# Ones set by memset, matmuls ahead of the first norm, own semaphores for two small loads, and a later clearing of two tables

**Trace summary.** The page is one execution under the profiler, slowest core; times in us unless marked ns, Lnnn a source line. Parts: engine busy times, 40 slices in busy tenths (PEclk is TensorE's granted clock), DMA queues, the critical chain, the costliest instruction groups (busy, mean ns, idle before and its releaser), DMA issues.

```text
span 2126.6 us, 52497 instructions
## 1 busy us (share of the span) xinstructions
PE 2049.3 (96%) x24075; PEld 1486.0 (70%) x24075; DVE 720.1 (34%) x1555; ACT 412.5 (19%) x864; POOL 78.0 (4%) x112
## 2 busy tenths in 40 slices
PE   6999999999999999999999999999999999999987
PEld 4766667767999986766667766666666866666655
DVE  4353455453777555443454533000000000000214
ACT  2412442211000013312442112111101110111112
POOL 1000000000000001000000001000000000000101
PEclk9999999999999999999999999999999999999998
DMA  8212222233433434212222233999999999999960
GB/s 343 100 62 81 89 82 73 101 119 119 139 139 139 149 138 165 100 61 84 90 92 82 82 133 137 410 411 385 409 380 367 417 369 413 379 390 396 392 255 25
DMA packets 68131, 441.09 MB, mean 207 GB/s; under 512 B 8160, under 2 KB 10464, under 8 KB 24000
## 3 DMA queue, kind: packets, MB, share of 16 engines
q1 hardware_dynamic: 59936, 408.58, 50.0%
q0 software_dynamic: 7280, 28.36, 3.6%
q10 hardware_dynamic: 688, 0.72, 0.1%
HBM read 419.96 MB, written 17.67 MB: 206 GB/s over the span
## 4 chain that ended last, share of the span: by engine, by line
PE 91%; DVE 5%; ACT 1%; issue 1%; DMA 1%; POOL 0%; DVEq 0%; SPq 0%; ACTq 0%; POOLq 0%
PE PJ L684 28%; PE Q L1289 18%; PE Q L1201 7%; PE Q L1320 7%; PE PJ L1201 5%; PE Q L1321 4%; PE Q L1290 4%; PE PJ L803 3%; PE Q L696 2%; PE Q L709 1%; PE Q L691 1%; PE Q L965 1%; PE PJ L1298 1%; PE Q L980 1%; PE Q L782 1%
## 5 line engine op out<-in xcount | busy, mean ns | idle before, releaser
L684 PE MATMUL PJ<-u,ring 128*128 128x320 f32 x2112 | 599.1, 439 | 12.3 <-ACT mix L1560 7.8
L684 PEld LDWEIGHTS PJ<-u,ring 128*128 128x128 f32 x2112 | 399.4, 192 | 185.6 <-issue 21.5
L1289 PE MATMUL Q<-ring,mix 128*32 128x256 f32 (+1 forms) x4224 | 290.5, 361 | 1.2 <-ACT mix L1785 0.9
L1290 PE MATMUL Q<-mix 128*32 128x256 f32 (+1 forms) x1344 | 281.0, 362 | 0.0
L2548 DVE TENSOR_TENSOR mix<-mix,Q 128x256 f32<-128x256 f32 (+1 forms) x72 | 28.7, 398 | 665.7 <-PE Q L1290 659.5
L1289 PEld LDWEIGHTS Q<-ring,mix 128*32 128x32 f32 x4224 | 173.9, 110 | 70.0 <-issue 6.9
L1290 PE MATMUL Q<-ring,mix 128*32 128x256 f32 (+1 forms) x960 | 198.0, 361 | 0.0
L1289 PE MATMUL Q<-mix 128*32 128x256 f32 (+1 forms) x2688 | 189.6, 363 | 0.2 <-issue 0.2
L1290 PEld LDWEIGHTS Q<-mix 128*32 128x32 f32 x1344 | 142.9, 109 | 8.8 <-issue 0.6
L1289 PEld LDWEIGHTS Q<-mix 128*32 128x32 f32 x2688 | 106.7, 109 | 56.1 <-issue 5.1
L1320 PE MATMUL Q<-mix 128*32 128x256 f32 x1728 | 129.9, 379 | 0.0
(11 more groups left out here) (499 smaller groups left out, 2616.1 us busy)
## 6 DMA issues: line engine op xcount, KB each, us to landing
ring<-in_slabs_dram SPq DMA_DIRECT2D x122, 1024.0 KB, 4.9
ring<-in_xslabs_dram SPq DMA_DIRECT2D x110, 1024.0 KB, 10.9
mix<-in_xslabs_dram SPq DMA_DIRECT2D x106, 1024.0 KB, 10.9
ring<-in_xslabs_dram SPq DMA_DIRECT2D x38, 768.0 KB, 8.8
mix<-in_xslabs_dram SPq DMA_DIRECT2D x26, 768.0 KB, 8.3
xrows<-BR POOLq DMA_DIRECT2D x3, 896.0 KB, 16.3
stg<-xrows POOLq DMA_DIRECT2D x7, 384.0 KB, 11.3
yrows<-mix POOLq DMA_DIRECT2D x7, 384.0 KB, 8.1
```

Of the source, the lines that this page charges most:

```text
L684: last = mmul(out, w[:, k - k0, j * 128:(j + 1) * 128], rhs[:, k, :], start=(start and k == k0), stop=(stop and k == k1 - 1))
L1289: mmul(out[TW * t:TW * t + TW, :], xg[:, k, TW * t:TW * t + TW], wa[:, k, :], start=(k == 0), stop=(k == KT - 1))
L1290: last = mmul(out[3 * TW:, :], xg[:, k, TW * a:TW * a + TW], wb[:, k, :], start=(k == 0), stop=(k == KT - 1))
```

**Timings so far.**

| what | value |
|---|---|
| median of 3 runs | 2127.9 us (2126.01 to 2131.64) |
| the profiled execution's own time | 2128.43 us |
| its span | 2126.6 us |
| PE busy | 2049.3 us (96%) |
| PE in the chain that ended last | 91% |
| PE busy in 0 to 10 us / 33 to 41 us | 0.07 / 0.25 us |
| DVE busy, ACT busy over the span | 720.1 us, 412.5 us |
| mean granted TensorE clock | 0.992 |

**Reference program.**

```python
def rmsnorm(x, g):
    xf = x.astype(F32)
    y = xf * lax.rsqrt(jnp.mean(xf * xf, axis=-1, keepdims=True) + EPS)
    return (y * g.astype(F32)).astype(x.dtype)

def causal_conv(x, buf, w, b=None):
    l = x.shape[1]
    xp = jnp.concatenate([buf.astype(x.dtype), x], axis=1)
    y = w[0] * xp[:, :l]
    for j in range(1, CONV_W):
        y = y + w[j] * xp[:, j:j + l]
    ...

def mixer_block(u, st, w, lb):
    (gdn_in, gdn_b, gdn_a, ..., ml_i, ml_f, ml_o, gates) = split_cols(u @ w['w_in'])
    qkv, gdn_conv_new = causal_conv(gdn_in, st['gdn_conv'], w['gdn_conv_w'])
    ...

def trunk(x, p, states, prm):
    for l in range(DEPTH):
        mix, new = mixer_block(rmsnorm(h, prm['g_mix'][l]), st, wl, lb_all[l])
        h = h + mix
        u = rmsnorm(h, prm['g_ffn'][l])
        # layer 0: dense SwiGLU; layer 1: top-2 of 8 SwiGLU experts; then the per-layer embedding
    y = rmsnorm(h, prm['g_final'])
```

**Modification.** ONES and the two EPS constants are set by VectorE's memset in place of a load of their own. ScalarE runs one Square on a scratch column before it waits for the input. TensorE runs twelve 128x128 matmuls whose result nobody reads, and then the eight norm tiles ahead of the raw product instead of interleaved with it. The small loads are issued when slab 0 has landed instead of after the first norm's reciprocal; gate weights and halo have semaphores of their own, on which the gate projection and the convolution wait. The clearing is issued after VectorE's step `rn` of the first mixer instead of right behind the loads.

```diff
--- before.py
+++ after.py
@@ -270,8 +270,9 @@
 
         slab_in = [sem(f"slab_in{i}") for i in range(R)]
         slab_done = sem("slab_done")
+        gates_in, halo_in = sem("gates_in"), sem("halo_in")
         consts_in, layer_in, ple_in, out_sem = sem("consts_in"), sem("layer_in"), sem("ple_in"), sem("out_sem")
-        ones_in, par_in = sem("ones_in"), sem("par_in")
+        ones_set, par_in = sem("ones_set"), sem("par_in")
         h_done, y_out = sem("h_done"), sem("y_out")
         scaled, raw_half, raw_out = sem("scaled"), sem("raw_half"), sem("raw_out")
         h_in = [sem(f"h_in{i}") for i in range(4)]
@@ -478,6 +479,7 @@
             return ring[:, n % R, :].rearrange("p (k c) -> p k c", k=2)
 
         N_CLEAR = 5
+        N_WARM = 12
         LAST = (PJ[:, 0, 0:T], PJ[:, 1, 0:T], Q1[:, 1, 0:T], Q0[:, 1, 0:T])
         BACK = ((),) * 6 + ((0, 1), (2, 3, 4), (5, 6, 7))
         block = ctx.enter_context(nc.Block())
@@ -567,24 +569,24 @@
                     pool.wait_ge(h_done, 3 * l)
                     pool.wait_ge(out_sem, 16 * N_OUTS[0])
                 else:
-                    pool.wait_ge(*norm_dve.at(0, "rstd"))
-                pool.dma_start(wsm[:], wsm_d[l]).then_inc(layer_in, 16)
-                pool.dma_start(sconv[:], st_conv[l]).then_inc(layer_in, 16)
+                    pool.wait_ge(slab_in[0], 16)
+                pool.dma_start(wsm[:], wsm_d[l]).then_inc(gates_in, 16)
+                pool.dma_start(sconv[:], st_conv[l]).then_inc(halo_in, 16)
                 pool.dma_start(stg[:], st_gdn[l]).then_inc(layer_in, 16)
                 pool.dma_start(sth[:], st_hg[l]).then_inc(layer_in, 16)
                 pool.dma_start(sts[:], st_ssd[l]).then_inc(layer_in, 16)
                 pool.dma_start(stm[:], st_mlc[l]).then_inc(layer_in, 16)
                 pool.dma_start(stn[:], st_mln[l]).then_inc(layer_in, 16)
                 pool.dma_start(stmm[:], st_mlm[l]).then_inc(layer_in, 16)
-                if l == 0:
-                    pool.wait_ge(clear_set, 1)
-                    clear_rows(xrows, CAP, NE * CAP)
-                    clear_rows(yrows, (NE - 1) * CAP, ROWS)
-
                 def store(dst, src):
                     N_OUTS[0] += 1
                     pool.dma_start(dst, src).then_inc(out_sem, 16)
 
+                if l == 0:
+                    pool.wait_ge(clear_set, 1)
+                    pool.wait_ge(*gd_dve.at(l, "rn"))
+                    clear_rows(xrows, CAP, NE * CAP)
+                    clear_rows(yrows, (NE - 1) * CAP, ROWS)
                 pool.wait_ge(*gd_dve.at(l, f"s{NPB - 1}"))
                 store(o_gdn_p[l], Sp[:, NPB % 2, :, 0:64])
                 if l == DEPTH - 1:
@@ -644,7 +646,7 @@
             square_sum(N_NORM - 1)
 
         N_CONSTS = 16
-        PER_L_IN = 16 * 8
+        PER_L_IN = 16 * 6
 
 
         @block.tensor
@@ -664,8 +666,6 @@
                     mmul(Q0[:, 0, 0:T], ONES, sqh[:, 0, :], start=True, stop=False)
                     return
                 pe.wait_ge(*norm_act.at(k, f"sq{i}"))
-                if k == 0 and i == 0:
-                    pe.wait_ge(ones_in, 16)
                 last = mmul(Q0[:, 0, 0:T], ONES, sqh[:, i, :], start=(i == 0), stop=(i == KT - 1))
                 if i == KT - 1:
                     last.then_inc(*norm_pe.did(k, "ss"))
@@ -715,6 +715,13 @@
 
             def norm_and_raw(k, n, i0):
 
+                if k == 0:
+                    for i in range(KT):
+                        norm_tile(k, i)
+                    take(n)
+                    raw_tile(k, n, 0, 0, KT)
+                    raw_tile(k, n, 1, 0, KT)
+                    return
                 take(n)
                 raw_tile(k, n, 0, 0, i0)
                 for i in range(i0, KT):
@@ -727,6 +734,9 @@
             for l in range(DEPTH):
                 n0 = BASE[l]
                 if l == 0:
+                    pe.wait_ge(ones_set, 1)
+                    for i in range(N_WARM):
+                        mmul(Q2[:, 0, 0:128], ONES, ONES, start=True, stop=True)
                     norm_and_raw(0, n0, 0)
                 tile = [2]
 
@@ -808,7 +818,7 @@
                 proj(3)
 
                 pe.wait_ge(consts_in, N_CONSTS)
-                pe.wait_ge(layer_in, PER_L_IN * (l + 1))
+                pe.wait_ge(gates_in, 16 * (l + 1))
                 for half in range(2):
                     for g in range(4):
                         k = 4 * half + g
@@ -1470,7 +1480,6 @@
             av = nc.scalar.activation
             for i in range(0, 4, 2):
                 act.dma_start(h[:, 2 * i:2 * i + 2, :], xT[2 * i:2 * i + 2].rearrange("k p t -> p k t")).then_inc(h_in[i], 16)
-            act.dma_start(cst[:, 0:N_HEAD], cst_d[:, 0:N_HEAD]).then_inc(ones_in, 16)
 
             def norm_tile(k, i):
 
@@ -1484,7 +1493,7 @@
             def norm_root(k):
                 act.wait_ge(*norm_pe.at(k, "ss"))
                 if k == 0:
-                    act.wait_ge(ones_in, 16)
+                    act.wait_ge(ones_set, 2)
                 av(rstd[:, :], Q0[:, 0, 0:T], ACT.Sqrt, bias=EPSC[:, 0:1], scale=1.0 / DM).then_inc(*norm_act.did(k, "root"))
                 act.wait_ge(*norm_act.at(k, "root"))
 
@@ -1525,6 +1534,7 @@
             for l in range(DEPTH):
                 if l == 0:
                     act.wait_ge(warm_set, 1)
+                    av(warm[:, :], warm[:, :], ACT.Square)
                     for i in range(KT):
                         norm_tile(0, i)
                     act.wait_ge(*setup_dve.at(0, "sub"))
@@ -1903,7 +1913,10 @@
         @block.vector
         def _(dve):
             v = nc.vector
+            v.memset(ONES, 1.0).then_inc(ones_set, 1)
             v.memset(warm[:, :], 1.0).then_inc(warm_set, 1)
+            v.memset(EPSC[:, 0:1], EPS)
+            v.memset(EPSC[:, 1:2], 64 * EPS).then_inc(ones_set, 1)
 
             def norm(k):
                 dve.wait_ge(*norm_act.at(k, "root"))
@@ -1986,7 +1999,7 @@
                 dve.wait_ge(consts_in, N_CONSTS)
 
                 dve.wait_ge(*pads.at(l, "zero"))
-                dve.wait_ge(layer_in, PER_L_IN * (l + 1))
+                dve.wait_ge(halo_in, 16 * (l + 1))
 
                 samp = XP[:, :, 3 + SEQ:XPW].rearrange("p c (b t) -> p c b t", b=NB)
```

**Outcome.** New time over old: 0.9925, so faster.

The changed kernel took 2113.42 us (median of 4 runs, 2111.55 to 2115.76). In the same comparison the kernel before took 2129.44 us (4 runs, 2126.01 to 2131.64). The ratio is 0.9925, 95% interval [0.9911, 0.9939]. The medians are 16.0 us apart. The profiled execution of the changed kernel took 2115.76 us and its span was 2113.8 us, against a span of 2126.6 us before: 12.8 us less.

The account below looks back on a forecast made before the run. TensorE was taken to set the end, its chain nearly without idle time after the first 50 us. Gains of 5.9 and 11 us made 17, less about 1 us for waits and shared queues: 2112 us, range 2108 to 2118.

Parts of the forecast that it names:

- The start: TensorE's first passes: norm tiles finish before slab 0 lands, so the raw product ends near 18.6 us, 5.9 us earlier.
- The wait ahead of tile 4: TensorE before and in tile 4: own semaphores and earlier issue remove 7.75 us idle and 3.3 us slow clock, 11 us.
- the end of the norm's matmuls: On TensorE before the raw product: 16 matmuls of 0.27 us end near 9.8 us, while slab 0 is on its way.
- The two gains as a sum: Over the first 50 us: 5.9 us at the start plus 11 us ahead of and in tile 4 make 17 us.
- The issue at 10 us instead of 22: Halo and gate weights issued from about 10 us, landing in 2.5 us, let VectorE start at 21 to 25 us.
- The twelve idle matmuls: On TensorE before the norm tiles: 24 passes, over by 5 us, bring it up to pace.
- The clearing at no cost: Clearing moved to a time of low DMA load was to cost nothing visible.
- The way to be slower: Earlier small loads and later clears delay slabs and constants; TensorE starves at lower clock, ending near 2136 us; slower: chance 0.01.
- About 1 us given back by waits: Taken off the 17 us for returning waits and small loads sharing queues with slabs and constants: about 1 us.

Follow-up runs that it names:

- the norm part alone: Kernel before plus ones and EPS by memset, early Square, twelve idle matmuls, norm tiles ahead of raw product; small loads on one semaphore: 2130.97 us, ratio 1.0003.

**Why the prediction was right.**

2112 us were predicted, 2113.42 were measured, within the range of 2108 to 2118. The main cause is one wait. (Tiles are TensorE's output tiles, counted from 0; tile 2 is the first that is computed from the normed input, called the first ordinary tile below. The gate projection is the small product right behind tile 4, and its start is the marker that shows what the head of the kernel costs.) Before, VectorE's first convolution waited on a semaphore shared by eight loads, the last of which landed at 36.9 us, though it reads only the second of them. That held back ScalarE, which takes tiles out in program order, and so TensorE before tile 4. With gate weights and halo given semaphores of their own and nothing else changed, the gate projection behind tile 4 started at 37.27 us instead of 48.50 and the kernel took 2118.79 us against 2131.46, ratio 0.9938 [0.9921, 0.9954]. With everything else changed and that semaphore still shared, the ratio was 0.9996 [0.998, 1.0013]. The rest of the gain comes from the shorter norm: added to the split semaphores it brought the gate projection from 37.27 to 32.77 us, which total times do not resolve.

That the total came within 1.5 us is partly luck. The start was sized 1.1 us too high, and the 1 us taken off for losses did not come; the two errors cancel, and the 1.5 us that are left are the difference between the 2127.9 us from which the prediction set out and the 2129.44 us measured beside the changed kernel.

Point by point:

- **The wait ahead of tile 4, sized at 11 us** (7.75 of gap and 3.3 of low clock behind it). Right: 11.03 us between the first ordinary tile and the gate projection. Both parts go: the changed kernel has no gap, and its granted clock is 1.00 from 10 to 70 us. Before it was 0.62 in 41 to 49 us, behind a stretch in which TensorE was busy 0.25 of 8 us; microsecond by microsecond it reads 0.50 (the lower level, 1.2 GHz) from 37 to 47 us.
- **The start, sized at 5.9 us.** The mechanism is right and the size off: the first ordinary tile starts 4.78 us earlier. The mis-sized term is the end of the norm's matmuls, put at 9.8 us. The idle matmuls, scaled from two paces and put over at 5 us, took 5.49 us and were over at 6.56; the norm tiles waited behind them until 6.36 us and then took 4.87 us, beginning still at the low pace (the longest pass lasted 742 ns from its start to its end, the median 432); the raw product began at 11.07 us, with slab 0 there since about 10 us. The squares were not what held the norm tiles up: in the two kernels whose idle matmuls were shorter the squares came at the same times, and the norm tiles took 4.49 us. In four kernels with the same idle matmuls these took 4.86, 5.16, 5.49 and 5.49 us, and the first ordinary tile started 5.75, 5.45, 4.78 and 4.70 us earlier than before. So of the miss up to about 1 us comes and goes with when TensorE gets up to pace. The Trainium skill, "TensorE: Matmul & The Clock Gate", section "What's actually happening", says that the number of matmuls at the low pace differs from run to run of the same kernel; by that rule such a spread is to be expected. These durations agree with it as far as they go: they are single executions of four kernels that begin alike, not repeated runs of one.
- **The two gains as a sum.** As a sum for the whole change it held, but the first term is not one by itself, and the prediction did not say so. With the norm part alone the first ordinary tile came 5.45 us earlier, the gap ahead of tile 4 grew from 7.75 to 13.86 us, and the ratio was 1.0003 [0.999, 1.0015]. Behind split semaphores the same part brought 4.5 us at the gate projection. The 5 us are worth something only once the shared wait is gone.
- **The issue at 10 us instead of 22, counted among the reasons, with 2.5 us to landing.** Issued at 10.71 us the halo took 7.7 us to land, not 2.5, which had been measured at 23 us where the DMA engines were for a moment half idle (share 0.46 in 23 to 24 us). It landed at 18.4 us, still 3.5 us before it was used. But the early issue was not needed. With the loads issued behind the reciprocal again and the clearing right behind them, the rest kept, the gate projection started at 32.77 us (32.69 in the changed kernel) and the ratio was 0.9914 [0.9889, 0.9938]. Nor could it have replaced the semaphores: issued at 13.83 us and still shared, the last load let VectorE go on only at 37.20 us. In the seven kernels traced it was issued between 13.8 and 26.2 us and landed at 36.3 to 37.6. In the one just named the slabs, the constants and the other small loads kept the DMA engines full to 35 us, which fits a last load that waits for the bytes ahead of it. In the last two microseconds before that landing their share was only 0.08 and 0.04; what it waited for then is not shown.
- **The twelve idle matmuls** are worth 1.2 us at the gate projection (33.89 us without them, 32.69 with), which total times cannot resolve. The rest of the norm part carries the other 3.6 of the 4.78 us; the early table load and the new order were not parted.
- **The clearing at no cost.** Right as far as shown: with the clearing early and the loads late TensorE started the same group of matmuls in the second layer at 1287.46 us, with the clearing late and the loads early at 1287.37. The two were moved together, so a cost of one that the other makes good is not excluded.
- **The way to be slower, slabs and constants held back until TensorE starves.** It did not come: the constants took 16.1 us to land instead of 14.7, and TensorE was busy without a gap from 10 to 70 us.
- **About 1 us given back by waits.** No wait came back that the traces show: the lead is 15.81 us at the gate projection and 15.83 us at 1287 us, with three short stretches at the lower clock in either kernel between the two. In the profiled execution 3 us were lost later and by something else, a granted clock of 0.54 in 1300 to 1310 us.

**What to carry to other kernels.**

When a wait names the last of a group of loads, look at what the consumer reads: a semaphore for the load that it needs was worth 11 us here, and issuing the whole group 12 us earlier was worth 0.4 even with the shorter norm beside it, since its last load landed at about 37 us whenever it was issued. Two gains in series on one path are not independent: work ahead of a wait that ends at a fixed time is worth nothing until that wait is gone, so take the wait away first. And price a gap of TensorE with the low clock that follows it: here 7.75 us of idleness cost 3.3 us more in the tile behind. That price did not grow with the gap: behind 13.86 and 13.79 us, in the kernels with the norm part alone and with everything but the semaphores, it was 2.7 and 2.6 us.

**What was not expected of the hardware.**

The lower clock also came late in the kernel, without a long gap of TensorE: in the kernel before the clock was 0.83 in 380 to 390 us, a stretch in which TensorE was busy all ten microseconds. In the changed kernel at the router, the small products that pick the experts, the ten microseconds ahead had 9.46 us busy with small matmuls at clock 1.00, and the next ten were granted 0.54. The kernel with late issue and early clearing had 0.55 at the same place, with a timeline that lies within 0.2 us of the changed kernel's; the one without idle matmuls, 3 us later, lost as much. The kernel before and the one with the norm part alone, which come there 15 us later, had 1.00 and took 2.43 us for the group that took 3.49. Between them lie the kernel with the semaphores alone, which took 4.08 us for that group and 7.20 for the next (5.57 at the full clock), and the one with all but the semaphores, which took 3.97 and 5.57. So up to 4.2 us come and go in the same work. The five that come there first lost time and the two that come last did not, but these are single executions, and why the clock falls there these runs do not settle.

Small transfers overtook large ones of another queue. In the changed kernel the constants were issued at 4.03 us and landed at about 20.1; the halo was issued at 10.71 us and landed at 18.4. The Trainium skill, "DMA: Bandwidth & Descriptors", section "Queues, rings and completion order", has each DMA engine take turns between the queues that hold work for it; by that rule a short transfer need not wait for all that was issued earlier elsewhere, and this row agrees.
